# Layer 0's first modulation weights in transfers of two slots and a ring of five pairs

## The diff under test

Two slots that follow each other lie side by side in memory, in an array of their own (`ada_first`), and come in one transfer of 1 MB, 8 KB in each partition. The ring has five places of two slots: three in the six first places of the old ring, one in the room of the bias and one in that of the keys, neither of which is in use so early. The matmuls are the same; they wait for the pair. What is left of `ada_all` is numbered from its new start.

```diff
+ADA_PAIRS = 5
...
+        ada_flat = ada.rearrange("p r n -> p (r n)")
+        ada_pair = [ada_flat[:, 2 * q * SLOT:2 * (q + 1) * SLOT] for q in range(3)]
+        ada_pair += [sb("ada_bias_room", [P, 2 * SLOT], at=bias_at)[:], sb("ada_key_room", [P, 2 * SLOT], at=kT_at)[:]]
...
-        ada_in = [sem(f"ada_in{i}") for i in range(ADA_RING)]
+        ada_in = [sem(f"ada_in{i}") for i in range(ADA_PAIRS)]
...
-            def load_ada(a):
-                need(sp, ada_used, a + 1 - ADA_RING)
-                r = a % ADA_RING
-                sp.dma_start(ada[:, r, :], t_in["ada_all"][a]).then_inc(ada_in[r], 16)
+            def load_ada(q):
+                need(sp, ada_used, 2 * (q + 1 - ADA_PAIRS))
+                sp.dma_start(ada_pair[q % ADA_PAIRS], t_in["ada_first"][q]).then_inc(ada_in[q % ADA_PAIRS], 16)
...
-            for j in range(SPC):
-                load_ada(j)
+            for q in range(SPC // 2):
+                load_ada(q)
             for e in range(1, SLICES):
                 for half in range(2):
                     load_w(2 * e - 2 + half)
-                    for j in range(SPC // 2):
-                        load_ada(SPC * e + SPC // 2 * half + j)
+                    for q in range(2):
+                        load_ada(SPC // 2 * e + 2 * half + q)
...
                     for half in range(2):
                         at = SPC * e + 2 * v + half
-                        landed(pe, ada_in, at)
+                        landed(pe, ada_in, at // 2)
+                        slot = ada_pair[at // 2 % ADA_PAIRS][:, at % 2 * SLOT:(at % 2 + 1) * SLOT]
                         for kk in range(KPS):
                             k = 4 * v + 2 * half + kk
                             g = k % 4
                             last = pe.matmul(AD[32 * g:32 * g + 32, :], silu_c[:, k, :],
-                                             ada[:, at % ADA_RING, kk * CH:(kk + 1) * CH],
+                                             slot[:, kk * CH:(kk + 1) * CH],
                                              start=(v == 0), stop=(v == 3), tile_position=(0, 32 * g))
                         last.then_inc(ada_used, 1)
```

More of the change, by code:

```diff
@@ L441, in load_visit @@
                     need(sp, p_used, p + 1 - P_RING)
-                    sp.dma_start(p_ring[:, p % P_RING, :], t_in["ada_all"][2 * HALVES + p])\
+                    sp.dma_start(p_ring[:, p % P_RING, :], t_in["ada_all"][p])\
                         .then_inc(p_in[p % P_RING], 16)
@@ L448, in load_spare @@
                     place = spare[4 * first + n]
-                    sp.dma_start(place, t_in["ada_all"][5 * HALVES + 4 * first + n]
+                    sp.dma_start(place, t_in["ada_all"][3 * HALVES + 4 * first + n]
                                  .rearrange("p (g n) -> p g n", g=2)).then_inc(spare_in[first], 16)
@@ L454, in load_sum @@
                 third, half = SUMS[v // KT]
-                at = third * HALVES + 2 * (v % KT) + half
+                at = (third - 2) * HALVES + 2 * (v % KT) + half
                 sp.dma_start(v_ring[:, v % V_RING, :], t_in["ada_all"][at]).then_inc(v_in[v % V_RING], 16)
@@ L459, in load_gate_sum @@
                 need(sp, gv_used, v + 1 - V_RING)
-                at = 5 * HALVES + 2 * (KT - V_GATE + v % V_GATE) + v // V_GATE
+                at = 3 * HALVES + 2 * (KT - V_GATE + v % V_GATE) + v // V_GATE
                 sp.dma_start(gate_ring[:, v % V_RING, :], t_in["ada_all"][at]).then_inc(gv_in[v % V_RING], 16)
@@ L2343, in lay_out @@
     arrays["w_all"][:2 * SPC] = first.transpose(1, 0, 2, 3).reshape(2 * SPC, P, SLOT)
-    arrays["ada_all"] = np.stack([f["l0_ada_w"], f["l1_ada_w"]]).reshape(2, KT, P, 3, 2, SLOT)\
+    rows = np.stack([f["l0_ada_w"], f["l1_ada_w"]]).reshape(2, KT, P, 3, 2, SLOT)\
         .transpose(0, 3, 1, 4, 2, 5).reshape(6 * HALVES, P, SLOT)
-    arrays["ada_all"][:2 * HALVES] = f["l0_ada_w"][:, :2 * D].reshape(SPC, KPS, P, 2, SLICES, KPS * P)\
-        .transpose(4, 0, 2, 1, 3, 5).reshape(2 * HALVES, P, SLOT)
+    arrays["ada_all"] = np.ascontiguousarray(rows[2 * HALVES:])
+    first = f["l0_ada_w"][:, :2 * D].reshape(SPC // 2, 2, KPS, P, 2, SLICES, KPS * P)
+    arrays["ada_first"] = np.ascontiguousarray(
+        first.transpose(5, 0, 3, 1, 2, 4, 6).reshape(HALVES, P, 2 * SLOT))
     columns = [f[n].reshape(KT, P).T for n in ("c_ctx", "c", "l0_norm", "l1_norm")]
```

## What the kernel has to compute

```python
def adaln(c, w, b):
    m = jax.nn.silu(c) @ w + b
    shift, scale, gate = jnp.split(m, 3, axis=-1)
    return shift[:, None], scale[:, None], gate[:, None]
...
    shift, scale, gate = adaln(c_ctx[None], ada_ws[i], ada_bs[i])
    h = rmsnorm(x, norms[i]) * (1.0 + scale) + shift
    if i % 2 == 0:
        out, st = l0_context(h, l0_w_in, l0_q_norm, l0_k_norm, l0_w_out)
...
def l0_split(h, w_in):
    B, S, _ = h.shape
    idx = np.cumsum([A_WIDTH, A_KV_WIDTH, A_KV_WIDTH, B_WIDTH, B_WIDTH, B_WIDTH]).tolist()
    q_a, k_a, v_a, q_b, k_b, v_b, gate = jnp.split(h @ w_in, idx, axis=-1)
```

## Where the time went without the edit

| what | value |
|---|---|
| median of 3 runs | 1311.41 us (1310.19 to 1311.83) |
| profiled execution, its own time | 1311.15 us |
| its span in the profile | 1309.3 us |
| TensorE matmul busy (PE) | 1285.6 us, 98% |
| VectorE busy (DVE) | 773.3 us, 59% |
| ScalarE busy (ACT) | 518.5 us, 40% |
| DMA over the span | 257.16 MB, mean 196 GB/s |
| DMA in the first three of 40 slices | 381, 396, 397 GB/s |
| modulation slots, issue to landing (median, of 160) | 6.8 us |
| granted TensorE clock | 0.998 |

### Its profile

How to read it: one execution, slowest core, us unless ns; L and a number is a source line. 1 busy time by engine, 2 the same in 40 slices (tenths; PEclk the granted TensorE clock), 3 DMA queues, 4 the chain that set the end, 5 groups by cost and what they waited for, 6 DMA issues and landing times.

```text
span 1309.3 us, 16989 instructions
## 1 busy us (share of the span) xinstructions
PE 1285.6 (98%) x6579; PEld 1022.8 (78%) x6579; DVE 773.3 (59%) x1129; ACT 518.5 (40%) x898; POOL 58.9 (4%) x80
## 2 busy tenths in 40 slices
PE   6999999999999999999999999999999999999997
PEld 2556677888888878888887788887888888888885
DVE  3344755866666766764875477883544444454445
ACT  4224343353333333354333834333443333333333
POOL 0000300000000010000001100000000000000000
PEclk9999999999999999999999999999999999999999
DMA  9999787455666467545876566763322212216443
GB/s 381 396 397 406 278 308 270 146 155 185 217 217 210 130 200 241 201 131 199 274 275 211 183 223 205 231 212 114 115 94 65 65 50 65 65 57 241 153 153 136
DMA packets 70128, 257.16 MB, mean 196 GB/s; under 512 B 8504, under 2 KB 8632, under 8 KB 69024
## 3 DMA queue, kind: packets, MB, share of 16 engines
q1 hardware_dynamic: 64224, 234.96, 51.8%
q0 software_dynamic: 5536, 20.52, 4.8%
q10 hardware_dynamic: 288, 0.59, 0.1%
HBM read 248.10 MB, written 7.93 MB: 196 GB/s over the span
## 4 chain that ended last, share of the span: by engine, by line
PE 94%; DMA 3%; DVE 1%; issue 1%; ACT 0%; POOL 0%; SPq 0%; POOLq 0%; ACTq 0%
PE gemm L535 20%; PE gemm L537 20%; PE gemm L536 19%; PE attended L754 4%; PE turned L691 4%; PE gemm L507 2%; PE gemm L509 2%; PE gemm L508 2%; PE ada_bank L670 2%; PE scores L1010 2%; DMA w_raw<-in_w_all 2%; DMA ada<-in_ada_all 1%; PE scores L1014 1%; PE ada_bank L615 1%; PE scores L727 1%; PE scores L691 1%
## 5 line engine op out<-in xcount | busy, mean ns | idle before, releaser
L1502 DVE TENSOR_TENSOR w_lo<-w_raw,w_hi 128x1024 fp32r<-128x1024 f32 x241 | 294.9, 1227 | 286.5 <-ACT w_hi L1086 285.8
L535 PE MATMUL gemm<-w_hi,act_lo 128*128 128x512 f32 x1146 | 459.1, 401 | 0.9 <-DVE act_lo L1514 0.5
L537 PE MATMUL gemm<-w_hi,act_hi 128*128 128x512 f32 x1146 | 447.5, 391 | 0.0
L536 PE MATMUL gemm<-w_lo,act_hi 128*128 128x512 f32 x1146 | 446.7, 390 | 0.0
L1086 ACT ACTIVATE w_hi<-w_raw 128x1024 fp32r<-128x1024 f32 x241 | 252.6, 1056 | 282.2 <-PE gemm L537 229.6
L535 PEld LDWEIGHTS gemm<-w_hi,act_lo 128*128 128x128 f32 x1146 | 215.4, 188 | 53.6 <-issue 10.9
L537 PEld LDWEIGHTS gemm<-w_hi,act_hi 128*128 128x128 f32 x1146 | 215.1, 188 | 46.5
L536 PEld LDWEIGHTS gemm<-w_lo,act_hi 128*128 128x128 f32 x1146 | 215.6, 188 | 42.0
L1700 DVE TENSOR_REDUCE nmax<-scores 128x1 f32<-128x384 f32 (+2 forms) x96 | 41.1, 449 | 73.9 <-PE scores L1014 48.6
L1146 ACT ACTIVATE prob<-scores,nmax 128x384 f32<-128x384 f32 (+2 forms) x96 | 47.5, 496 | 84.2 <-DVE nmax L1700 77.5
L1588 DVE SCALAR_TENSOR_TENSOR ada<-ada,silu_c 128x1024 f32<-128x1024 f32 x62 | 79.7, 1322 | 0.0
(11 more groups left out here) (344 smaller groups left out, 1566.3 us busy)
## 6 DMA issues: line engine op xcount, KB each, us to landing
w_raw<-in_w_all SPq DMA_DIRECT2D x245, 512.0 KB, 3.7
ada<-in_ada_all SPq DMA_DIRECT2D x160, 512.0 KB, 6.8
gate_ring<-in_ada_all SPq DMA_DIRECT2D x24, 512.0 KB, 4.6
gate_bc<-gate_scratch POOLq DMA_DIRECT2D x4, 1024.0 KB, 7.8
st<-x_scratch POOLq DMA_DIRECT2D x4, 768.0 KB, 5.1
x_scratch<-u POOLq DMA_DIRECT2D x3, 768.0 KB, 4.6
u<-in_x_sample SPq DMA_DIRECT2D x2, 1024.0 KB, 8.0
st<-in_x_sample POOLq DMA_DIRECT2D x4, 512.0 KB, 7.5
```

Of the source, the lines that this page charges most:

```text
L535: pe.matmul(bank_[:], alo, whi[:, kk], start=first, stop=False)
L536: pe.matmul(bank_[:], ahi, wlo[:, kk], start=False, stop=False)
L537: last = pe.matmul(bank_[:], ahi, whi[:, kk], start=False, stop=end)
L1502: dve.tensor_tensor(w_lo[:, r, 0:width], w_raw[:, r, 0:width], hi_slot(w)[:, 0:width].bitcast(F32), ALU.subtract).then_inc(lo_ready, 1)
```

## Expected

Transfers and TensorE were taken as almost level limits through the first 120 us. Gains of 1.5, 0.3 and 1.1 us less about 0.5 us for pairs were summed to near -2.2 us: 1309.2 us, range 1307.3 to 1311.4.

## Timing with the edit

About level: a run takes 0.17% less time than it did.

The kernel with the change takes 1309.11 us (median of 22 runs, 1308.22 to 1310.18) against 1311.49 us (22 runs): a ratio of 0.9983, 95% interval 0.9976 to 0.9989, or 2.4 us less. The profiled execution took 1309.05 us with a span of 1307.2 us.

The account below looks back on a forecast made before the run.

Parts of the forecast that it names:

- The bound: First 120 us: transfers at about 410 GB/s and TensorE stand almost level; TensorE lacks data, 13.61 us a slice against 13.02.
- Longer runs: Modulation slots in 8 KB runs: two per cent on four fifths of the bytes, about 1.5 us, plus 0.3 at the start.
- The dip: Transfers between 45 and 50 us, at 322 GB/s: the deeper ring can close the dip, gaining 1.1 us.
- The ring in the steady part: The load queue's 71.4 us of waiting for modulation matmuls was called no prize, because the engines stay full meanwhile.
- TensorE's own floor: Five slices from 41.41 to 109.45 us: 13.02 us a slice without waits caps their gain at 2.9 us.
- The grain: At the start, a pair usable only when whole leaves eight matmuls instead of four after the last landing, costing about 0.5 us.
- The rival: Longer runs move no faster; coarse pairs delay later weights 0.3 us in each of seven slices: 1313.5 us; chance of slower 0.06.

## Afterwards

### Why the prediction was right, and where it was wrong

**The main cause.** In the kernel before, the first 120 us are bound by transfers, with TensorE's own work, 12.85 us a slice, just under them. The change made the transfers faster: from 400 to 417 GB/s between 60 and 90 us. One slice of the modulation, 256 channels, brings ten slots of 0.524 MB and a side load of 0.13 MB, 5.37 MB. At 401 GB/s, the mean of before over 60 to 115 us, that is 13.4 us; at 417 it is 12.9 us, and the kernel after takes 12.88 us from 68.93 us on. The larger part comes from the runs of 8 KB. With everything else of the change kept and the runs put back to 4 KB, the rate fell to 407 GB/s and the time rose from 1309.1 to 1310.65 us, 1.5 us. The rest comes from a deeper ring: ten slots loaded singly in runs of 4 KB moved 408 GB/s and took 1310.27 us, 1.2 us less than before. That this part is more than noise is shown better by its trace, one of each kernel, than by its time, whose interval of the ratio ends at 1.0001. The two sum to more than the gain of 2.4 us; the difference would be the price of pairs, 0.4 us, which is within the noise. Four pairs do all that five do, 1309.08 us; three pairs take 1317.79 us.

**Bound and size.** The forecast of 1309.2 us, from longer runs, a ring that closes the dip and a small price for the grain, met 1309.11 us, a gain of 0.18%; within 0.2% was also what it held most likely. The bound and the gain from longer runs were right, and the gain stayed to the end of the kernel: profiled time less the first product of the next stage is 1188.2 to 1188.4 us in all seven kernels. That the sum came out so close is luck. The ring was to gain 1.1 us by closing the dip, which it did not close. Ten single slots gained 1.2 us, of which the dip, 348 GB/s for 322, can give 5 us x 26 / 410 = 0.3 us; the rest came where the prediction had put nothing. The terms as written also add to 2.4 us, not 2.2; the 1.5 us for the steady runs is 1.36 us when worked out.

**Longer runs.** Two per cent was read off a stretch from 9 to 11 us, taken for the token loads, and 1.5 us plus 0.3 us at the start came of it. Undoing the runs alone cost 1.5 us and 2.4% of the rate. The reading itself was weak: a third of the bytes of that stretch were slots in runs of 4 KB already, and the next stretch, slots alone, moved 418 GB/s as well:

```profile
11.00:13.00 2.00, 0.42 (x2) 0.22 (x4) 0.00 (x0) 1.83 (x2) 0.00 (x0) 1.00 1.02 418
```

Two microseconds are too short for a step of 2%. From 13 to 30 us the kernel before moved 410 GB/s and the kernel after 422. The Trainium skill, DMA: Bandwidth & Descriptors, section "Why small descriptors are slow (HBM only)", names a fixed cost that each packet and each operation carries. By that rule longer runs are faster, and the rates of 407 and 417 GB/s agree in direction.

**The dip: this step failed.** The prediction had the deeper ring close the dip of 45 to 50 us and gain 1.1 us by it. The dip went from 322 to 271 GB/s instead. Ten single slots in runs of 4 KB moved 348 GB/s there, four pairs of 8 KB 307, so a deeper ring closes it in no kernel. It is not the ring running dry. GpSimd issues the loads of the two head gains at 41 us, each of which reads one row of 512 bytes for all 128 partitions. With them left out the stretch moved 419 GB/s, TensorE's 0.7 us of idling there went, and the kernel took 1307.53 us.

**The ring in the steady part: put at nothing.** The 71.4 us that the load queue waited for free places were called no prize, because the engines stay full meanwhile. They did not quite: the kernel before had microseconds of 307 to 389 GB/s between 85 and 93 us, and ten single slots in runs of 4 KB lifted 400 to 408 GB/s. That is where the deeper ring paid most.

**TensorE's own floor: mis-sized.** A slice without a wait was taken as 13.02 us from one slice of before. That slice held a wait. ScalarE had waited 5.62 us for a weight slot, until 91.08 us, and came to copying the sums only then, so that TensorE's turning of them took 0.60 us in the chain of before, where it takes 0.44 us in the kernel without the gain loads:

```profile
92.74 0.60 PE turned L691 x4
```

```profile
102.11 0.44 PE turned L695 x4
```

Without the gain loads a slice takes 12.85 us, five times out of five. The cap of 2.9 us on five slices is therefore 5 x (13.61 - 12.85) = 3.8 us. The kernel after stands within 0.03 us of that floor from 68.93 us on, and the kernel without the gain loads reaches it everywhere, so a still faster stream would bring nothing in these slices.

**The grain.** 0.5 us was charged for pairs that are usable only when whole. Pairs of 4 KB against single slots of 4 KB cost 0.4 us by the medians, which is within the noise, so the size of this term stays open. The late start is plain in the profiles: in the kernel after, the first modulation matmul starts at 14.01 us instead of 12.58 us, and the matmuls before the first product wait 1.33 us for a pair.

**The rival.** The slower side, 1313.5 us, had longer runs move no faster and seven slices wait 0.3 us more each for weights that come behind the pairs. With the change, ScalarE's wait for the weight slots, from 20 to 140 us, fell from 41.6 to 38.8 us. Where the runs were put back to 4 KB, the profile has a loss of that size: from the start of the slice at 69.00 us to the first product of the next stage it took 53.8 us, and the kernel of ten single slots took 52.7 us, 0.27 us less in each of four slices. That is one profile of each, so it hints at the rival's mechanism and does not show it.

### What to carry to other kernels

Where a stage's transfers keep all engines busy, look at the rate per length of run in the same trace, over a stretch of ten microseconds or more. Here a layout in which two tiles that are always used together lie side by side in each partition was worth 2.4% of the rate. Change the depth of the ring and the size of the transfer as two steps, and find the smallest depth that keeps the rate up; here it was eight slots in four pairs, where three pairs cost 6.2 us against before. A dip in which the rate falls much further than the DMA share (271 GB/s at 0.95, against 417 at 1.02) was not a starving queue here; where three pairs ran dry from 60 to 90 us, 0.94 still moved 368 GB/s. Look for a small load beside such a dip, such as a row read for all partitions, and move that to a stretch that is not bound by transfers.

### What was not expected of the hardware

- Two loads of 64 KB, each one row of 512 bytes read 128 times, disturb all traffic for some 3 us. Their packets held 31.6% of the DMA engines' time from 44 to 50 us for 0.13 of 1.79 MB. The rows of the kernel after, around it:

```profile
44.00:46.00 2.00, 2.00 (x10) 1.66 (x9) 0.54 (x1) 0.00 (x0) 0.00 (x0) 1.00 1.22 305
46.00:48.00 2.00, 2.00 (x14) 0.93 (x13) 0.00 (x0) 0.00 (x0) 0.00 (x0) 1.00 0.79 168
48.00:50.00 2.00, 1.30 (x12) 0.16 (x8) 0.00 (x0) 0.00 (x0) 0.00 (x0) 1.00 1.01 420
```

  Whether it is the one address or the short rows wasn't tried. It is not the queue that they come through: the cosines, 0.13 MB with rows of 1 KB through the same queue, held 5.6% from 54 to 60 us and leave no such dip.
- A run seems to have a fixed cost. Sixteen engines at 408 GB/s in runs of 4 KB spend 4096 x 16 / 408 = 160.6 ns on a run. From 5 to 14 us the kernel after moves runs of 8 KB alone:

```profile
5.00:14.00 9.00, 0.00 (x0) 0.03 (x1) 0.17 (x1) 6.00 (x6) 0.23 (x1) 1.00 1.01 426
```

  That is 8192 x 16 / 426 = 307.7 ns. If the rest of the time goes by the byte, an estimate of the fixed part is 2 x 160.6 - 307.7 = 13.5 ns for each run. It is rough: 411 GB/s for runs of 4 KB, as from 13 to 30 us with five pairs of them, makes it 11.2 ns.
- In the kernel with three pairs TensorE was busy for 1.06 us and 0.62 us of two stretches of 2 us, from 49 to 53 us. The next two stretches had a granted clock of 0.62 and 0.52, the lower level of 1.2 GHz for most of them; its products took 0.43 us each in the chain, instead of 0.24 us at 2.4 GHz, until about 57 us. The wait of 2.33 us thus cost more than itself. The Trainium skill, TensorE: Matmul & The Clock Gate, section "What's actually happening", has an engine that idled at that lower level, and this trace agrees.
